# Mixture-of-experts loop: the gather of the next tile's tokens moved behind the scatter of the last one

**Profile.** The page is one execution under the profiler, slowest core; times in us unless marked ns, Lnnn a source line. Parts: engine busy times, 40 slices in busy tenths (PEclk is TensorE's granted clock), DMA queues, the critical chain, the costliest instruction groups (busy, mean ns, idle before and its releaser), DMA issues.

```text
span 1657.8 us, 20014 instructions
## 1 busy us (share of the span) xinstructions
PE 1537.1 (93%) x6686; PEld 1196.4 (72%) x6686; DVE 1351.4 (82%) x960; ACT 995.0 (60%) x785; POOL 593.7 (36%) x307
## 2 busy tenths in 40 slices
PE   3998888896799999999999999999999999999983
PEld 3655454444678888888888888888888888888872
DVE  5434266765779999999999999999999999999991
ACT  3142322402467777777777777777777777777771
POOL 1010000100334544454554455554445454445451
PEclk8999999997799999999999999999999999999996
DMA  9902113135679999999999999999999999999964
GB/s 384 347 8 77 51 53 128 29 117 203 243 288 364 368 368 370 379 370 383 380 368 370 375 390 367 375 363 361 372 383 376 371 368 365 370 379 379 372 250 139
DMA packets 108833, 497.37 MB, mean 300 GB/s; under 512 B 12956, under 2 KB 23048, under 8 KB 74956
## 3 DMA queue, kind: packets, MB, share of 16 engines
q1 hardware_dynamic: 98552, 470.51, 72.9%
q0 software_dynamic: 9936, 26.23, 6.8%
q10 hardware_dynamic: 324, 0.36, 0.1%
HBM read 482.34 MB, written 24.41 MB: 306 GB/s over the span
## 4 chain that ended last, share of the span: by engine, by line
PE 86%; DVE 6%; DMA 3%; ACT 2%; SPq 1%; issue 1%; POOL 0%; DVEq 0%; POOLq 0%; ACTq 0%
PE PS L711 44%; PE PS L723 21%; PE PS L506 4%; PE PS L663 3%; PE PS L730 2%; PE PS L702 2%; PE PS L744 2%; PE PS L601 2%; PE PS L512 1%; DMA MBC<-in_w_mod 1%; PE PS L559 1%; PE PS L571 1%; PE PS L737 1%; DMA acc<-Y,ROWC 1%; DVE MT L1183 1%
## 5 line engine op out<-in xcount | busy, mean ns | idle before, releaser
L1326 DVE TENSOR_TENSOR WL<-RINGB,WH 128x2048 fp32r<-128x2048 f32 x396 | 971.8, 2485 | 77.2 <-ACT WH L931 75.1
L931 ACT ACTIVATE WH<-RINGB 128x2048 fp32r<-128x2048 f32 x396 | 756.1, 1918 | 288.0 <-PE PS L711 209.4
L711 PE MATMUL PS<-WH,XH 128*128 128x512 f32 x1024 | 402.9, 393 | 3.3 <-DVE UC L1335 3.3
L711 PE MATMUL PS<-WL,XH 128*128 128x512 f32 x1024 | 400.1, 391 | 0.0
L711 PE MATMUL PS<-WH,XL 128*128 128x512 f32 x1024 | 399.3, 390 | 0.0
L711 PEld LDWEIGHTS PS<-WH,XH 128*128 128x128 f32 x1024 | 192.9, 188 | 42.7 <-issue 3.7
L711 PEld LDWEIGHTS PS<-WL,XH 128*128 128x128 f32 x1024 | 192.7, 188 | 40.9
L711 PEld LDWEIGHTS PS<-WH,XL 128*128 128x128 f32 x1024 | 193.1, 189 | 39.4
L723 PE MATMUL PS<-WH,AH 128*128 128x512 f32 x528 | 209.5, 397 | 5.8 <-DVE AL L1340 5.8
L723 PE MATMUL PS<-WH,AL 128*128 128x512 f32 x528 | 206.6, 391 | 0.0
L723 PE MATMUL PS<-WL,AH 128*128 128x512 f32 x528 | 206.5, 391 | 0.0
(11 more groups left out here) (260 smaller groups left out, 1490.5 us busy)
## 6 DMA issues: line engine op xcount, KB each, us to landing
RINGB<-in_w_gate_up SPq DMA_DIRECT2D x264, 1024.0 KB, 8.1
RINGB<-in_w_down SPq DMA_DIRECT2D x132, 1024.0 KB, 7.1
WIN<-in_w_in SPq DMA_DIRECT2D x3, 3072.0 KB, 24.4
MBC<-in_w_mod SPq DMA_DIRECT2D x4, 2048.0 KB, 19.7
MBR<-in_w_mod SPq DMA_DIRECT2D x8, 1024.0 KB, 17.4
MB<-in_w_mod SPq DMA_DIRECT2D x8, 1024.0 KB, 5.3
WOUT<-in_w_out SPq DMA_DIRECT2D x1, 4096.0 KB, 12.6
X<-in_x SPq DMA_DIRECT2D x1, 2048.0 KB, 8.1
```

The lines of the kernel that those rows point to most:

```text
L711: mm = pe.matmul(PS[:, 2 + g, :], xs[:, k, :], ws[:, b, g * 512:(g + 1) * 512], start=(k == 0 and n == 0), stop=False, skip_group_check=True)
L931: act.activation(WH[:, b, :], RINGB[:, slot, :], ACT.Copy).then_inc(hi_done, 1)
L1326: v.tensor_tensor(WL[:, b, :], RINGB[:, slot, :], WH[:, b, :].bitcast(F32), ALU.subtract).then_inc(lo_done, 1)
```

**Old kernel.**

| | before |
|---|---|
| median of 3 runs | 1659.49 us (1650.91 to 1659.85) |
| profiled execution: its time, its span | 1659.49 us, 1657.8 us |
| granted TensorE clock, mean | 0.961 |
| busy share of the span: PE / PEld / DVE / ACT / POOL | 93% / 72% / 82% / 60% / 36% |
| DMA engines, 900 to 1200 us | 98% busy, 368 GB/s |
| GpSimd (POOL), 900 to 1200 us | busy 142.91 us |

**Reference program.**

```python
def moe_ffn(h, w_router, b_router, w_gate_up, b_gate_up, w_down, b_down):
    logits = jnp.dot(hf, w_router) + b_router
    top_logit, top_e = lax.top_k(logits, TOP_K)            # 4 of 32
    weights = jax.nn.softmax(top_logit, axis=-1)
    ...
    xs = hf[row_tok].reshape(n_blocks, MOE_BLOCK, D)       # rows gathered by expert
    def expert_block(args):
        xb, e = args
        gu = xb @ w_gate_up[e] + b_gate_up[e]
        gate = jnp.minimum(gu[:, :D_FF], SWIGLU_LIMIT)
        up = jnp.clip(gu[:, D_FF:], -SWIGLU_LIMIT, SWIGLU_LIMIT)
        act = (up + 1.0) * gate * jax.nn.sigmoid(SWIGLU_ALPHA * gate)
        return act @ w_down[e] + b_down[e]
    ys = lax.map(expert_block, (xs, block_e)).reshape(n_rows, D)
    out = jnp.zeros((n_tok, D), h.dtype).at[row_tok].add(ys * row_w[:, None])
```

**Change tried.** The gather for a tile is no longer issued right behind the turning that frees XG, ahead of `gated` and of the scatter; it is issued at the start of the next turn of GpSimd's loop, so behind the scatter of the turn before. In `scatter` the copy of the row index into ROWC moves from the head, ahead of the wait for Y, to a place behind the scaling of Y and the copy of WC, directly ahead of the indirect DMA. The gather in front of the loop for tile 2 goes away, and with it one gather in all. The index of TOKC is written in another way for the same elements.

```diff
             def gather(i, n):
-                g.tensor_copy(TOKC[:, 0:1], TOKF[:].rearrange("p a i -> p (a i)")[:, bass.ds(i, 1)]).then_inc(idx_step, 1)
+                g.tensor_copy(TOKC[:, 0:1], TOKF[:, 0, bass.ds(i, 1)]).then_inc(idx_step, 1)
                 g.wait_ge(h2_out, 16 * NT)
                 g.wait_ge(idx_step, n)
                 g.indirect_dma_start(XG[:], None, h2_dram,
@@
             def scatter(i):
-                g.tensor_copy(ROWC[:, 0:1], TOKF[:, 1, bass.ds(i, 1)]).then_inc(row_step, 1)
+                g.wait_ge(y_kept, i + 2)
                 g.wait_ge(acc_in, 16 * NT)
-                g.wait_ge(y_kept, i + 2)
                 g.tensor_tensor(Y[:], Y[:], ROW["gt2"][:], ALU.mult).then_inc(y_gated, 1)
                 g.tensor_copy(WC[:, 0:1], SLOTW[:, bass.ds(i + 1, 1)]).then_inc(weight_ready, 1)
+                g.tensor_copy(ROWC[:, 0:1], TOKF[:, 1, bass.ds(i, 1)]).then_inc(row_step, 1)
                 g.wait_ge(h2_out, 16 * NT)
@@
             gather(1, 1)
-            g.wait_ge(rows_turned, 2)
-            gather(2, 2)
             gated(1)
             with g.Fori(0, last_tile) as i:
+                g.wait_ge(rows_turned, i + 2)
+                gather(i + 2, i + 2)
                 e = g.value_load(TILE_E[0:1, bass.ds(i + 1, 1)], min_val=0, max_val=E - 1)
                 g.wait_ge(sel_used, i + 1)
                 selector(e)
-                g.wait_ge(rows_turned, i + 3)
-                gather(i + 3, i + 3)
                 g.wait_ge(y_added, i * 16 + 16)
                 g.sem_inc(y_free, 1)
                 gated(i + 2)
@@
-            g.wait_ge(gathered, last_tile * 16 + 48)
+            g.wait_ge(gathered, last_tile * 16 + 32)
```

**Forecast.** The prediction took the tensor engine to bound the expert loop, at 35.83 us for each of 32 turns. It summed 1659.5 us before + 0 in the loop + 0.3 at the end to about 1660 us, range 1652 to 1705 us.

**Outcome.** The edit cost 1.5% of the run time.

The changed kernel takes 1682.15 us (median; 1680.66 to 1686.69), against 1659.33 us for the kernel before (median of the three executions in the table and a fourth of 1659.16 us): 22.8 us more. Over all executions the ratio is 1.0154 with a 95% interval of 1.0116 to 1.0192 (the two medians alone give 1.0138). It is slower, by about 1.5%, clear of the spread of the executions.

What follows compares the result with a forecast made beforehand.

Steps and rivals of the forecast that it cites:

- likeliest case: Expert loop: the tensor engine still never waits, plus 0 us in the loop; no change had a chance of 0.54.
- TensorE sets the pace of the loop, so the change can only make the gather late: Expert loop: gathered rows are turned every 35.83 us, 32 times; work taken off GpSimd cannot shorten that.
- The small copies cost about 2.24 us each while VectorE is busy: GpSimd's loop: row-index copy 2.24 us like its neighbour, token-index copy up to 2.24 us, both with VectorE busy.
- The gather is issued 14.3 us after Y's scaling begins: GpSimd's loop: after weight copy, row copy, scatter and token-index copy, the gather is issued near 1266.6 us.
- The gather lands 7.8 us after its issue: GpSimd's loop: landing time kept from the kernel before, so the gather lands at 1274.4 us, the turning due at 1275.1.
- TensorE still never waits: Expert loop: the gather still lands before the next turning of rows is due, so the loop gains 0 us.
- The stated way to a slower kernel: Expert loop: gather data queues behind the scatter's, landing 1.5 us late each turn, 48 us, giving 1708 us; slower: chance 0.40.
- A margin of 0.7 us: Expert loop: estimated slack of the gather before the next turning, down from about 26 us.
- That the loss repeats: Expert loop: the next scatter hangs on the same tile, so a late gather costs 1.5 us in each of 32 turns.
- The end of the kernel costs a few tenths, as the row copy there is short: Kernel's end: the row-index copy stands before the last scatter but is short with VectorE idle, adding 0.3 us.

**Why the prediction was right in its range and wrong in its likeliest case.**

The forecast was 1660 us, no change, with a range of 1652 to 1705 us; 1682 us was measured. The step that failed is the landing time of the gather, taken as 7.8 us; it was 10.8 us. The main cause of the loss: the move put the gather behind the scatter on a chain that closes once a turn (down of a tile, Y, scaling, weight copy, row copy, scatter issue, index copy, gather issue and landing, turning of the rows, down of the next tile), and the move of the row copy made that chain longer than TensorE's own 35.83 us: with it the gather was issued 12.59 instead of 10.65 us after the scaling of Y began and took 10.8 instead of 9.2 us to land, while the two together could take 22.8 us. TensorE then waited for the gathered rows in 27 of 32 turns, 21.3 us in all, where it had not waited before; the span grew by the same 21.3 us. With the row copy alone put back early the kernel took 1660.2 us, with the gather alone put ahead of the scatter 1657.0 us (the kernel before beside them: 1657.9 us), and with the row copy early but a copy that nothing reads in its late place 1679.7 us (before: 1659.5 us).

- **TensorE sets the pace of the loop, so the change can only make the gather late.** Right. TensorE's busy time stayed (1537.1 and 1535.5 us), and all the loss is its wait for the gathered rows (XG).
- **The small copies cost about 2.24 us each while VectorE is busy.** Right for the row copy, which took 2.25 us in each turn; the index copy took about 1.6. After the loop, with VectorE quiet, the same row copy took 0.18 us, as these two rows of GpSimd's timeline in the kernel after show:

```profile
1601.07 2.25 POOL L1480 CAST ROWC<-TOKF 128x1 int32 x1
...
1655.62 0.18 POOL L1480 CAST ROWC<-TOKF 128x1 int32 x1
```

  In the kernel before, the index copy took 0.18 us where it fell beside a VectorE operation that reads PSUM:

```profile
1204.00 1.22 DVE L1334 TENSOR_SCALAR GC<-PS 128x1024 f32<-128x1024 f32 x1
1204.47 0.18 POOL L1467 CAST TOKC<-TOKF 128x1 int32 x1 [13.94 <-PE PS L702]
```

  The Trainium skill, page SBUF — State Buffer, section "SBUF: two separate sides", says that VectorE with two SBUF inputs and a GpSimd operation that reads SBUF exclude each other for a whole instruction. The trace agrees as far as it goes: the length of such a copy is near that of one of VectorE's splits (2.29 us), which read two SBUF tiles. No run here took VectorE's splits away, so it is not proven.
- **The gather is issued 14.3 us after Y's scaling begins.** Measured 12.6 us, so this term was too long by 1.7 us: scaling took 2.60 instead of 3.13 us, the index copy began 2.34 us after the scatter's issue began, not after all of 3.50 us, and took 1.62 instead of 2.24 us; against that 0.6 us more passed in front of the scatter's issue.
- **The gather lands 7.8 us after its issue.** This is the term that failed. It was read where the gather ran with no scatter near it; 4.8 us behind a scatter it took 10.6 to 10.8 us, 3 us more. The sum was to leave 0.7 us to spare; 12.6 + 10.8 = 23.4 us stood against 22.8 us of room instead. The step from there, "TensorE still never waits", fell with it. The issue that came 1.7 us early hid more than half of this error; without that luck the wait would have been about 2.3 us a turn, an estimate from these terms.
- **The stated way to a slower kernel** was this one: the gather lands behind the scatter's data, too late, and the loss comes back in each turn, 32 x 1.5 = 48 us. That the gather lands late and every turn pays is what happened, at 0.67 us a turn. Its 1708 us were too many, and their 1.5 us rest on a gather that lands 4.0 us after the scatter, for which the forecast gives no row; it measured 3.2 us. That this way had a chance of 0.40 and not more than one half was the misjudgment. A margin of 0.7 us made of six terms, one of them read in other surroundings, was no reason to call the wait unlikely.
- **That the loss repeats** is borne out by the longer chain: one more copy of 2.26 us a turn made the wait longer by 76.7 us in all, 2.4 us a turn, though GpSimd was busy only 36% of the span. That kernel took 1800.2 us in its one execution.
- **The end of the kernel costs a few tenths, as the row copy there is short.** Right: it took 0.18 us, and from the last scaling of Y to the end of the span there were 1679.1 - 1653.2 = 25.9 us, against 1657.8 - 1632.1 = 25.7 us before.

Why the gather lands later is settled only in part. The trace shows the order of the two transfers in GpSimd's DMA queue (q0). Here are its packets, MB and share of the 16 engines in the kernel after, in the six microseconds from 1245 to 1251; the scatter had been issued at 1238.56 and the gather at 1243.37:

```profile
q0 software_dynamic: 29, 0.12, 60.7%
q0 software_dynamic: 37, 0.15, 75.7%
q0 software_dynamic: 29, 0.12, 59.3%
q0 software_dynamic: 23, 0.09, 47.0%
q0 software_dynamic: 35, 0.05, 24.7%
q0 software_dynamic: 54, 0.07, 19.9%
```

In the first four a packet is about 4.1 KB, a whole row, as in the scatter of the kernel before (1262 to 1274 us: 144 packets, 0.52 MB). From 1249 on the mean packet is far smaller, as in its gather (1245 to 1249 us: 144 packets, 0.23 MB). So in this turn the gather's packets followed the scatter's. How much of the 3 us this costs stays open. The gather's issue took 2.74 us instead of 1.07, and with the gather ahead of the scatter, where no scatter stood before it, an issue of 2.27 us went with 8.7 us to landing, so some 1.2 us came without a scatter in front. But with one more copy on the chain the issue took 1.07 us and the landing was still 10.7 us. In the changed kernel and with one more copy the gather lands some 3.2 us after the scatter does (4.81 + 10.8 - 12.4, and 5.29 + 10.7 - 12.8); with the row copy early it was only 2 us after. No experiment varied the distance of the two transfers alone.

**What to carry to other kernels.**

A prefetch that is early by most of a loop turn has a margin that can be read from the trace; moving it is free until the chain that leads to it, counted from the same point one turn earlier, is as long as the turn of the engine that sets the pace, and beyond that each added microsecond is paid in every turn (here 2.4 us of wait a turn for one more copy of 2.26 us, and slower matmuls beside it). Add up that whole chain, with the landing time that a transfer has in its new neighbourhood, and if the margin left is smaller than the uncertainty of one term, treat "it waits" as at least as likely as "it doesn't". A low busy share of an engine says nothing about it: GpSimd stood idle two thirds of the time and was still on the chain.

**What the runs showed of the hardware.**

- An indirect gather into a tile of 128 rows of 4 KB took a median of 7.5 us from issue to landing in the kernel before, 8.7 us when issued 11 us ahead of the scatter, 9.2 us when issued 5.1 us behind an indirect scatter with add and 10.8 us when 4.8 us behind it; the scatter took 12.2 to 12.5 us in all of these. The two were not of one size: in the kernel before one gather moved 0.23 MB and one scatter 0.52 MB, each in 144 packets.
- Where TensorE waited 2.16 us its granted clock stayed at 1.00; where it waited 3.85 us the clock fell to 0.50, and it stood at 1.00 again from 1254 us, after work had begun again at 1250.77. In the kernel with one more copy that cost 42.6 us over the run beside 76.7 us of waits, so lengthening a wait cost more than the wait. The Trainium skill, page TensorE: Matmul & The Clock Gate, section "What's actually happening", has the array's clock throttled by default and released by activity; the rows agree (0.50 toward the end of the long wait, 1.00 again once work had resumed). In the changed kernel, with waits of at most 1.5 us, TensorE's busy time did not grow.
